# Convolution projections as single float32 matmuls, and one block of the second feed-forward moved ahead

## The diff under test

The 16 convolution blocks are no longer split. TensorE reads them from the raw slots as plain float32, against hF, the sum of the two halves of h for the 130 tokens, which GpSimd makes once. Per channel tile there is one matmul. ScalarE copies the result out, VectorE has no part in it. The raw slot of such a block is free when TensorE is done with it, and the split slots are numbered without these blocks. In the second feed-forward, block 0 of chunk 1 is multiplied between blocks 1 and 2 of chunk 0, and lies there in the stream; chunk 1 has its other three blocks after chunk 0's. Two smaller things: VectorE no longer waits at the end of each slot, and ScalarE's early Sqrt in the second feed-forward (which has the root's table loaded) stands after the last actT copy.

```diff
+OPENING = ((0, 1, 3, 4), (2, 5, 6, 7))
+END[("gu", 1, 0)] += 1
...
+WHOLE = range(FIRST[("cu", 0)], END[("cu", DT - 1)])
+SPLITS = [n for n in range(BLOCKS) if n not in WHOLE]
+SPLIT_NO = {n: k for k, n in enumerate(SPLITS)}
...
@@ fetch @@
                 if k >= RAW:
-                    sp.wait_ge(*lows(RING[k - RAW]))
+                    n = RING[k - RAW]
+                    if n in WHOLE:
+                        sp.wait_ge(block_done, n + 1)
+                    else:
+                        sp.wait_ge(*lows(n))
...
@@ GpSimd @@
+            pool.wait_ge(h_low, channel(1, DT - 1))
+            pool.tensor_tensor(hF[:, :, :], hT[:, 0, :, 2 * P - CONV_TOK:].bitcast(F32),
+                               hT[:, 1, :, 2 * P - CONV_TOK:].bitcast(F32), ALU.add).then_inc(hF_made, 1)
...
@@ TensorE @@
             def conv_columns(n, o):
-                pe.wait_ge(*lows(FIRST[("cu", 0)] + n))
-                conv_tokens = slice(2 * P - CONV_TOK, 2 * P)
+                block = FIRST[("cu", 0)] + n
+                pe.wait_ge(*come_in(block))
                 for kt in range(DT):
-                    w_high, w_low = parts(FIRST[("cu", 0)] + n, kt * P, (kt + 1) * P)
-                    pe.matmul(o[:, 0:2 * CONV_TOK], w_high, hT[:, :, kt, conv_tokens], start=kt == 0, stop=False)
-                    ins = pe.matmul(o[:, 0:CONV_TOK], w_low, hT[:, 0, kt, conv_tokens], start=False, stop=kt == DT - 1)
+                    ins = pe.matmul(o[:, 0:CONV_TOK], come(block)[:, kt * P:(kt + 1) * P], hF[:, kt, :],
+                                    start=kt == 0, stop=kt == DT - 1)
                 ins.then_inc(block_done, 1)
...
-                for b in range(4):
-                    rows(("gu", f, c), (b,), [gu_bank(f, c, i) for i in range(len(tiles))],
-                         [tok(t) for t in tiles], hT, norm=3 * f if c == 0 else None,
-                         in_the_middle=in_second_block if b == 1 else None)
+                order = [(c, b) for b in range(4)]
+                if f == 1 and c < 2:
+                    order = ([(0, 0), (0, 1), (1, 0), (0, 2), (0, 3)], [(1, 1), (1, 2), (1, 3)])[c]
+                for d, b in order:
+                    rows(("gu", f, d), (b,), [gu_bank(f, d, i) for i in range(len(tiles))],
+                         [tok(t) for t in tiles], hT, norm=3 * f if d == 0 else None,
+                         in_the_middle=in_second_block if (d, b) == (0, 1) else None)
...
@@ ScalarE: keep (the same skip in VectorE's) @@
+                    if n in WHOLE:
+                        continue
+                    e.wait_ge(*come_in(n))
+                    if SPLIT_NO[n] >= SPLIT:
+                        e.wait_ge(block_done, SPLITS[SPLIT_NO[n] - SPLIT] + 1)
+                    e.activation(wsp[:, slot(n), 0, :], come(n), ACT.Copy).then_inc(high_made, 1)
...
@@ ScalarE: ffn @@
-                if f == 1:
-                    e.activation(junk[:, 0:1], epst[:, :], ACT.Sqrt)
                 keep(END[("down", f, CHUNKS - 3)] + SPLIT - 1)
                 actT_high_of(CHUNKS - 1)
+                if f == 1:
+                    e.activation(diag[:, 0, 0:1], epst[:, :], ACT.Sqrt)
...
@@ VectorE, the slots @@
-                if i < DT:
-                    after(slot_end(i) - 1)
-                    conv_sum(2 * i)
-                after(slot_end(i))
-                if i < DT:
-                    conv_sum(2 * i + 1)
+                keep(slot_end(i) + SPLIT - 2)
```

More of the change, by code:

```diff
@@ L114, with block_at @@
 RING = [n for n in range(HALVED, BLOCKS) if n // 2 not in AHEAD_PAIRS]
+def block_at(step, b):
+    if step in (("gu", 1, 0), ("gu", 1, 1)):
+        return FIRST[("gu", 1, 0)] + OPENING[step[2]][b]
+    return FIRST[step] + b
 def slot_end(i):
@@ L170, in build @@
         (sil, act, actT, begin, hot, inrange, rep,
-         qtok, att, qT, pt, xqT, kz, vv, cv, ktok, gc, rbc, cuw, cuv, ahead_pad, ahead_weights, ahead) = overlay(
+         qtok, att, qT, pt, xqT, kz, vv, cv, ktok, gc, rbc, cuw, cuv, hF, ahead_pad, ahead_weights, ahead) = overlay(
             [("sil", [P, 2, 2, FC], F32), ("act", [P, 2, 2, FC], F32), ("actT", [P, 2, 2, 2 * FC], F32R),
@@ L178, in build @@
              ("ktok", [P, 2, KVH * HD], F32), ("gc", [P, HALF], F32),
-             ("rbc", [P, 2 * P], F32), ("cuw", [P, 2, 2, CONV_TOK], F32), ("cuv", [P, 2, CONV_TOK], F32)],
+             ("rbc", [P, 2 * P], F32), ("cuw", [P, 2, 2, CONV_TOK], F32), ("cuv", [P, 2, CONV_TOK], F32), ("hF", [P, DT, CONV_TOK], F32)],
             [("ahead_pad", [P, 2 * D + DT * P + 8 * P], F32), ("ahead_weights", [P, 2, BLOCK], F32),
@@ L239, in build @@
         rden_made, values_out = sem("rden_made"), sem("values_out")
-        cu_summed, cu_multiplied, rbc_squared = sem("cu_summed"), sem("cu_multiplied"), sem("rbc_squared")
-        cu_high, cu_made, tap0, tap1, conv_made, conv_turned = (
-            sem(n) for n in ("cu_high", "cu_made", "tap0", "tap1", "conv_made", "conv_turned"))
+        cu_copied, cu_multiplied, rbc_squared = sem("cu_copied"), sem("cu_multiplied"), sem("rbc_squared")
+        hF_made, cu_made, tap0, tap1, conv_made, conv_turned = (
+            sem(n) for n in ("hF_made", "cu_made", "tap0", "tap1", "conv_made", "conv_turned"))
         gate_made = {g: sem(f"{g}_made") for g in GATES}
@@ L289, in lows, with slot, come_in @@
         def lows(n):
-            return low_made, n + 1
+            return low_made, SPLIT_NO[n] + 1
+        def slot(n):
+            return SPLIT_NO[n] % SPLIT
+        def come_in(n):
+            if n // 2 in AHEAD_PAIRS:
+                return ahead_in[AHEAD_PAIRS.index(n // 2)], 16
+            turn, at = divmod(RING.index(n), RAW)
+            return raw_in[at], 16 * (turn + 1)
         def tiles_of(f):
@@ L413, in _ @@
                     pool.wait_ge(rbc_squared, 1)
-                pool.wait_ge(cu_summed, 2 * i + 2)
+                pool.wait_ge(cu_copied, 2 * i + 2)
                 if i >= 2:
@@ L456, in parts @@
             def parts(n, a, b):
-                return [wsp[:, n % SPLIT, part, a:b] for part in range(2)]
+                return [wsp[:, slot(n), part, a:b] for part in range(2)]
             def both(src, kt, cols):
@@ L464, in rows @@
                 for b in blocks:
-                    n = FIRST[step] + b
+                    n = block_at(step, b)
                     if n >= HALVED:
@@ L684, in _ @@
                             pe.wait_ge(mk_made, 3)
+                            pe.wait_ge(hF_made, 1)
                         elif n == 1:
@@ L689, in _ @@
                         else:
-                            pe.wait_ge(cu_summed, n - 2)
+                            pe.wait_ge(cu_copied, n - 2)
                         conv_columns(n, cu_bank(n))
@@ L695, in _ @@
                     if i % 2 == 0 and gate < 3:
-                        pe.wait_ge(cu_summed, 2 * DT - 2 + gate)
+                        pe.wait_ge(cu_copied, 2 * DT - 2 + gate)
                     elif i % 2 == 0:
@@ L979, in gate_evac, with conv_copy @@
                              scale=rstd[:, 1, 1:2]).then_inc(gate_made[name], 1)
-            def conv_high(n):
+            def conv_copy(n):
                 if n >= 4:
                     e.wait_ge(cu_multiplied, n // 2 - 1)
-                e.activation(cuw[:, n // 2 % 2, n % 2, :], cu_bank(n)[:, 0:CONV_TOK], ACT.Copy).then_inc(cu_high, 1)
+                e.activation(cuw[:, n // 2 % 2, n % 2, :], cu_bank(n)[:, 0:CONV_TOK], ACT.Copy).then_inc(cu_copied, 1)
             def value_out(s):
@@ L994, in _ @@
                     after(slot_end(i) - 1)
-                    conv_high(2 * i)
+                    conv_copy(2 * i)
                 if i - 1 in VALUE_SLOT[1::2]:
@@ L1002, in _ @@
                 if i < DT:
-                    conv_high(2 * i + 1)
+                    conv_copy(2 * i + 1)
                 if i == 0:
@@ L1110, in keep @@
                 for n in range(emitted, min(upto, BLOCKS)):
-                    e.wait_ge(high_made, n + 1)
-                    e.tensor_tensor(wsp[:, n % SPLIT, 1, :], come(n),
-                                    wsp[:, n % SPLIT, 0, :].bitcast(F32), ALU.subtract).then_inc(low_made, 1)
+                    if n in WHOLE:
+                        continue
+                    e.wait_ge(high_made, SPLIT_NO[n] + 1)
+                    e.tensor_tensor(wsp[:, slot(n), 1, :], come(n),
+                                    wsp[:, slot(n), 0, :].bitcast(F32), ALU.subtract).then_inc(low_made, 1)
                 emitted = max(emitted, upto)
@@ L1350, in score @@
                 e.tensor_reduce(nmx[:, heads], bias[:, heads, :], AX.X, ALU.max, negate=True).then_inc(maxed, 1)
[L1352 to L1356, removed]
             def conv_taps(i):
@@ L1492, in weight_blocks, with blocks_in_steps @@
 def weight_blocks(w):
+    made = np.concatenate(list(blocks_in_steps(w)), 0)
+    at = FIRST[("gu", 1, 0)]
+    opening = made[at:at + 8].copy()
+    for c in range(2):
+        for b in range(4):
```

(5 more changed lines are left out.)

## The computation

```python
x = x + 0.5 * swiglu_ffn(rms_norm(x, ffn1_norm[l]), ...)
h = rms_norm(x, mix_norm[l])
q, k, v, c_pre, b_post, u, g_attn, g_conv = split_cols(h @ w_in[l], IN_WIDTHS)
attn = sliding_window_gqa(q, k, v, ...)
conv = b_post * short_conv(c_pre * u, conv_w[l])      # causal, width 3
merged = sigmoid(g_attn) * attn + sigmoid(g_conv) * conv
x = x + merged @ w_out[l]
x = x + memory_cross_attention(...)
x = x + 0.5 * swiglu_ffn(rms_norm(x, ffn2_norm[l]), ...)
```

## Where the time went without the edit

| | |
|---|---|
| time, median of 3 | 501.26 us (501.12 to 501.39) |
| profiled execution: time, span of the slowest core | 501.26 us, 499.7 us |
| spans of all cores | 498.5 to 499.7 us |
| PE (TensorE matmul) busy | 487.7 us, 98% |
| DVE (VectorE) busy | 384.7 us, 77% |
| ACT (ScalarE) busy | 329.3 us, 66% |
| chain that ended last, share of PE | 88% |
| moved by DMA | 125.67 MB, mean 252 GB/s |

### Its profile

One profiled execution on the slowest core, in us unless ns is written; L12 is line 12 of the kernel. 1 busy time (PEld: TensorE's weight loads), 2 busy tenths in 40 slices (PEclk: granted clock), 3 DMA queues, 4 the chain that ended last, 5 costly groups with the idle time before them and its releaser, 6 DMA issues.

```text
span 499.7 us, 8359 instructions; the slowest of 8 cores (498.5 to 499.7 us)
## 1 busy us (share of the span) xinstructions
PE 487.7 (98%) x2528; PEld 413.3 (83%) x2528; DVE 384.7 (77%) x496; ACT 329.3 (66%) x469; POOL 39.9 (8%) x72
## 2 busy tenths in 40 slices
PE   7999999999999999999999999999999999999994
PEld 6778888888888888988999888889788878888883
DVE  4779675876978587658988987986934979999794
ACT  5585444447535444579787888768864889888682
POOL 1003210111010000101121001200000100000001
PEclk9999999999999999999999999999999999999998
DMA  7997996745865766549977698999999999998961
GB/s 228 327 340 224 295 320 230 247 129 179 223 177 190 206 194 210 162 133 296 297 225 238 216 277 242 267 330 331 290 328 339 338 321 322 288 282 249 326 202 43
DMA packets 34875, 125.67 MB, mean 252 GB/s; under 512 B 4176, under 2 KB 4304, under 8 KB 34448
## 3 DMA queue, kind: packets, MB, share of 16 engines
q1 hardware_dynamic: 31632, 114.57, 72.3%
q0 software_dynamic: 2912, 10.23, 7.7%
q10 hardware_dynamic: 288, 0.34, 0.2%
HBM read 124.53 MB, written 0.59 MB: 250 GB/s over the span
## 4 chain that ended last, share of the span: by engine, by line
PE 88%; DMA 4%; DVE 2%; issue 2%; SPq 2%; ACT 1%; DVEq 0%; ACTq 0%
PE bank L452 25%; PE bank L454 25%; PE bank L453 24%; PE bank L494 4%; DMA raw<-in_weights 4%; PE bank L495 2%; PE bank L519 1%; PE bank L676 1%; DVE wsp L1112 1%; PE bank L556 1%; SPq L357 1%; SPq L348 1%; PE bank L780 1%; PE bank L662 1%; PE bank L574 1%
## 5 line engine op out<-in xcount | busy, mean ns | idle before, releaser
L834 ACT ACTIVATE wsp<-raw 128x1024 fp32r<-128x1024 f32 x204 | 212.3, 1059 | 96.2 <-PE bank L454 78.1
L1112 DVE TENSOR_TENSOR wsp<-raw,wsp 128x1024 fp32r<-128x1024 f32 x204 | 241.4, 1226 | 14.4 <-ACT wsp L834 13.3
L452 PE MATMUL bank<-wsp,hT 128*128 128x512 f32 x376 | 149.2, 397 | 2.6 <-DVE wsp L1163 1.4
L454 PE MATMUL bank<-wsp,hT 128*128 128x512 f32 x376 | 146.8, 390 | 0.0
L453 PE MATMUL bank<-wsp,hT 128*128 128x512 f32 x376 | 146.5, 390 | 0.0
L452 PEld LDWEIGHTS bank<-wsp,hT 128*128 128x128 f32 x376 | 70.6, 188 | 20.6 <-issue 6.9
L454 PEld LDWEIGHTS bank<-wsp,hT 128*128 128x128 f32 x376 | 70.6, 188 | 15.1
L453 PEld LDWEIGHTS bank<-wsp,hT 128*128 128x128 f32 x376 | 70.7, 188 | 13.6
L452 PE MATMUL bank<-wsp,actT 128*128 128x512 f32 x132 | 53.0, 402 | 0.0
L454 PE MATMUL bank<-wsp,actT 128*128 128x512 f32 x132 | 51.6, 391 | 0.0
L453 PE MATMUL bank<-wsp,actT 128*128 128x512 f32 x132 | 51.5, 390 | 0.0
(11 more groups left out here) (193 smaller groups left out, 579.0 us busy)
## 6 DMA issues: line engine op xcount, KB each, us to landing
raw<-in_weights SPq DMA_DIRECT2D x204, 512.0 KB, 6.9
begin<-in_weights SPq DMA_DIRECT2D x8, 384.0 KB, 7.9
ahead<-in_weights SPq DMA_DIRECT2D x3, 1024.0 KB, 11.8
rep<-rel_dram POOLq DMA_DIRECT2D x32, 64.0 KB, 5.4
xs<-in_x SPq DMA_DIRECT2D x1, 1024.0 KB, 18.8
begin<-in_mem POOLq DMA_DIRECT2D x1, 1024.0 KB, 10.8
begin<-in_memT POOLq DMA_DIRECT2D x1, 1024.0 KB, 16.4
ahead_bias<-in_weights POOLq DMA_DIRECT2D x1, 1024.0 KB, 11.5
```

The source lines that it names most:

```text
L452: pe.matmul(o, lhs[0], rhs[0], start=start, stop=False)
L454: return pe.matmul(o, lhs[1], rhs[0], start=False, stop=stop)
L834: e.activation(wsp[:, n % SPLIT, 0, :], come(n), ACT.Copy).then_inc(high_made, 1)
L1112: e.tensor_tensor(wsp[:, n % SPLIT, 1, :], come(n), wsp[:, n % SPLIT, 0, :].bitcast(F32), ALU.subtract).then_inc(low_made, 1)
```

## Forecast, written ahead of the run

TensorE was taken to bound the kernel, busy throughout the convolution stretch. 501.3 - 14.7 (convolution matmuls) - 0.6 (second feed-forward) + 3 (weight stream) = 489 us, range 485.5 to 494.0, chance of faster 0.95.

## Measured

Run time stayed within half a per cent, down by 0.36%.

| | before | after |
|---|---|---|
| time, median of 7 beside one another | 501.26 us | 499.4 us |
| ratio, 95% interval | | 0.9964 (0.9952 to 0.9975) |
| span of the slowest core in the profiled execution | 499.7 us | 497.6 us |

The change makes the kernel 1.9 us faster, 0.4%, well under the 2% from which a time counts as faster here. The forecast was 489.0 us, 485.5 to 494.0, a gain of 12.3 us.

What follows compares the result with a forecast made beforehand.

Steps and rivals of the forecast that it cites:

- The price of a plain float32 matmul: Convolution stretch: one 130-column matmul, priced from 0.117 us each, replaces a 0.23 us pair; 128 tiles save 14.7 us in all.
- The rest of the sum: Beside the 14.7 us convolution saving: 0.6 us gained in the second feed-forward, 3 us lost to the weight stream.
- The loss to the weight stream: Convolution stage's end and first gates: ScalarE waits for raw blocks ahead of its copies, TensorE behind it, 3 us (1 to 7).
- The converted work of VectorE and ScalarE: Convolution stage: the conversions, the sums and the copy hF are off the path that sets the end; no gain counted.
- The moved block: Second feed-forward: six matmuls needing only early channels fill TensorE's idle time before the next channel's h, about 0.6 us.

## Review

### Why the prediction was wrong

**The price of a plain float32 matmul was half of the true one.** This step failed, and it is the main cause of the outcome. The forecast took 32 rows of cross attention's value products, 3.73 us, for 32 matmuls and so 0.117 us each. The program issues 16: two pairs of heads, by two heads, two halves and two tiles of memory. Each is two records in the trace, with two weight loads, and costs 0.233 us by that row (0.223 by the distance of the starts). That is about the cost of the old pair of fp32r matmuls, 0.2325 us per channel tile. The changed kernel showed 0.224 us per tile, and the 128 tiles gave 1.1 us instead of 14.7. With the convolution's change alone, the second feed-forward in its old order, the kernel took 499.77 us, the whole gain. The sign was in the row itself: 32 records, of a loop that issues 16 matmuls.

What one float32 record costs is seen in the chain that ended last in the kernel before (start, us, what), for moving 64, 256 and 128 columns:

```profile
259.03 0.84 PE bank L676 x8
...
369.86 1.51 PE bank L761 x7
...
383.16 3.57 PE bank L780 x32
```

0.105, 0.216 and 0.112 us: from 128 to 256 columns it grows by 0.104, about two cycles of 2.4 GHz per column and record, four per matmul; below 128 columns it hardly falls. At 130 columns two records are 0.224 us. The Trainium skill, "FP8 and Floating Point Precision", TensorE Precision Notes, says that true FP32 takes four passes through the array. With about one column per cycle in a pass, as fp32r matmuls of 512 columns have it here (0.228 us), 4 x 130 / 2.4 GHz is an estimate of 217 ns by that page, and the trace agrees with 224. The Trainium skill, "TensorE: Matmul & The Clock Gate", LDWEIGHTS, says that a load takes the columns divided by 1.2, in ns, whatever the rows: 107 for 128. The 105 ns per record at 64 columns agree, if the load is what holds them; the loads' own records last 190 ns and overlap.

The old pair was near that floor too: 260 and 130 columns of fp32r took 0.17 and 0.06 us between starts, 0.2325 together, although at one column per cycle the 390 columns would stream in 0.163. Two weight loads per tile stood in the old form and stand in the new one. That they, and not the columns, held the old pair is argued from these numbers and wasn't tried by itself.

**The rest of the sum held within the range.** With the convolution's matmuls replaced by two bf16 matmuls per tile, 0.115 us together and so the forecast's price, the kernel took 491.76 us, where the forecast said 489.0, 485.5 to 494.0. So about a third of the saving of 15.0 us was lost again, and not all of it.

**The loss to the weight stream** was forecast as 3 us (1 to 7), ScalarE waiting for raw blocks ahead of its copies and TensorE behind it. In the changed kernel it didn't occur: the stage lasted 34.8 us instead of about 21, and the stream rested at 204 to 219 GB/s. With two bf16 matmuls per tile TensorE waited 3.2 us in just that way on the slowest core. The granted clock was not in the sum: there it was 0.50 of 2.4 GHz for some 6 us from the first of those waits on, and took about 2.6 us more.

**The converted work of VectorE and ScalarE** was called off the path. Nearly so: VectorE lost 21.3 us of busy time and the path got 0.5 of it, in the gates, where 0.4 us around one late conversion went.

**The moved block** was to fill 0.6 us of idle time. It filled 0.5 and the time stayed: with it alone in the kernel before, 501.56 us beside 501.43, ratio 1.0002 (0.9991 to 1.0013). The wait moved from 1.8 to 6.2 us behind the turns of x, to a converted block that VectorE made late, since it stood waiting for the root. With that conversion put ahead of the root the whole change took 499.48 us, beside 499.4, no less: then the wait stood before chunk 0's act, behind ScalarE's table load for SiLU. The forecast ended its chain at the first wait, where the chain of before already ran on through ScalarE's root, conversions and SiLU from 404.5 to 409.4 us, and through VectorE to TensorE's matmul at 411.30.

### What to carry to other kernels

Before the duration of a row becomes a price, count what the program issues and divide by that: a plain float32 matmul is two records here and costs about four cycles of 2.4 GHz per moving column from 128 columns up, so at 130 columns it is hardly cheaper (0.224 us) than the pair of fp32r matmuls, each with a weight load, that makes three products (0.2325 us). Taking 20 us of conversions from engines beside the full one brought half a microsecond. A wait that is filled gives only the distance to the next one on another engine; follow the chain past it before counting.

### What the runs showed of the hardware

- A bf16 matmul of 128 x 128 weights, read with a stride of two from float32, and 130 moving columns came every 0.059 us; its weight load lasted 98 ns, one of float32 or fp32r 188 to 192. The Trainium skill, "TensorE: Matmul & The Clock Gate", Weight-path perf modes, says that fast weight load is on with 128 weights that aren't FP32, and that it measured about twice as fast; the trace agrees for bf16 against float32, strided as it was.
- A transpose of a float32 tile by TensorE is one record, unlike a float32 matmul: the eight of q that the program issues are eight records, 0.11 us apart.
- With two bf16 matmuls per tile TensorE of one core did nothing from about 256.1 to 258.58 us. The granted clock was 1.00 up to 259 us, 0.81 from 259 to 260 and 0.50, the level of 1.2 GHz, from 260 to 266, while TensorE worked again but for a wait of 0.72 us; it was 1.00, 2.4 GHz, from 268 on. In the dip fp32r matmuls of 512 columns, 0.23 us apart at the full clock, started 0.43 us apart. Another core of the same run waited 2.82, 0.33 and 0.58 us in the same place and kept 1.00; what decided between the two isn't shown.
